# Expert dispatch through scratch arrays in HBM in place of one-hot matmuls, in a two-layer encoder on one core

## The chip, the cores and the metric

The kernel runs on one NeuronCore of a Trainium2 chip. The metric is the time of one execution on the device, in microseconds (us). The engines are TensorE (PE, with its weight loads shown as PEld), VectorE (DVE), ScalarE (ACT), GpSimd (POOL) and SyncE (SP); SP, ACT and POOL have a queue each from which they issue DMAs, and 16 DMA engines carry them out.

## The reference

Two layers over 256 tokens of width 1024. Each layer has a token mixer (latent attention, spatial gating, memory cross-attention) and a channel mixer, and a final RMSNorm follows. The channel mixer of layer 0 is a dense SwiGLU; that of layer 1 sends each token to the best 2 of 8 experts. The change touches the second:

```python
def moe_swiglu(h, w_router, w1, w3, w2):
    logits = (h @ w_router).astype(jnp.float32)
    top_v, top_i = lax.top_k(logits, TOP_K)            # TOP_K = 2
    wts = jax.nn.softmax(top_v, axis=-1)
    combine = jnp.sum(jax.nn.one_hot(top_i, N_EXPERTS) * wts[..., None], axis=-2)
    out = jnp.zeros_like(h)
    for e in range(N_EXPERTS):                         # 8 experts, inner width 3584
        out = out + combine[..., e:e + 1] * swiglu(h, w1[e], w3[e], w2[e])
    return out
# then x = rmsnorm(x + moe_swiglu(rmsnorm(x, g_ffn), ...), g_final)
```

## The kernel before

All weights are f32 and stream from HBM once. They come in pieces of 128 x 2048 (1 MB), through seven slots of `raw`, which SP fills; SP waits for a slot until VectorE has split its last piece. ScalarE rounds each piece to fp32r (`whi`, line 1289 for experts, 1077 before them), VectorE takes the difference (`wlo`, lines 1737 and 1379), into three slots each. TensorE multiplies in three products, high by high, high by low, low by high (`acc3`, line 586). The slot of piece i of `whi` is free when the matmuls of piece i - 3 are done.

An expert is a job of 128 slots, one per token that chose it; a second round of jobs (`JOBS` is 16) exists for experts with more than 128 tokens and is skipped by a flag if there is none. A job runs over seven blocks of 512 inner columns. Block b has w1(b), w3(b) and, one block later, down(b), that is w2: 42 pieces in all, six per block. The silu of the w1 result is taken by ScalarE, the product with the w3 result by VectorE (`g32_m`), TensorE transposes it (`hidden_T`, line 941), ScalarE and VectorE split it into `yT_hi` (line 1296) and `yT_lo` (line 1745), and down(b) accumulates into banks 4 and 5. Each engine's order of work is written by hand. The order of the splits is placed by `job_room(name)`: before a wait for the group `name`, ScalarE and VectorE first split every piece whose slot is free before that group.

Between two jobs TensorE does, in this order: down(5), `gather` half 0 for the next expert, `hidden_T(6)`, `gather` half 1, down(6), the scatter, and then, in the next job, w1(0), w3(0) and two transposes of `sel`. The gather (line 909) multiplies the split tokens `hn_part` by a one-hot matrix `sel` (tokens by slots), which VectorE makes by comparing `iota_cap` with the rank of each token (line 1706, in block 1 of the job before). ScalarE and VectorE scale and split the result into `hselT` (lines 1272 and 1717). The scatter (line 984) splits the result of down(6) into `y_part` (lines 1320 and 1771) and multiplies by `selT`; VectorE adds it to `x_sb` with the combine weight (line 1781). For the first expert there is a gather of its own (`gather0`) ahead of the loop, after the router. After the last expert ScalarE squares `x_sb` (line 1090) and VectorE applies the final norm (from line 1366, last line 1796).

The names in the trace are those of the memory: `yT` holds gated_m and hselT, `hT` holds y_part, sel and selT, `mT` holds hn_part, `pbuf` the silu and its product.

## Time and profile before

| | us |
|---|---|
| median of 3 runs | 1769.61 (1767.46 to 1770.31) |
| span of the profiled execution | 1767.0 |
| TensorE busy | 1702.2 (96%) |
| TensorE weight loads busy | 1477.5 (84%) |
| VectorE busy | 1320.6 (75%) |
| ScalarE busy | 1087.9 (62%) |
| GpSimd busy | 7.1 |
| DMA | 471.31 MB, mean 267 GB/s |

The span goes from the first to the last instruction of the profiled execution; the time of a run also holds what lies around it, and the profiled execution's time is known only as this span. The eight experts run from about 741 to 1755 us. Matmuls are pipelined and their ends are modelled, so the distance between starts tells what a matmul costs, not its duration.

### The profile page before, as it was taken

Reading aid. Unit: us, or ns where it says so; the run is one execution under the profiler, and the core shown is the slowest. Engines: PE = TensorE matmul, PEld = TensorE weight load, DVE = VectorE, ACT = ScalarE, POOL = GpSimd, SP = SyncE. Lnnn points to the kernel's source line nnn. Section 1 sums busy time; section 2 is a strip of 40 time slices with the busy share of each in tenths; the row PEclk is TensorE's granted clock in tenths of the full one; section 3 lists DMA queues with packets and bytes.
Section 4 is the critical chain, followed back from the end, with each engine's and each line's share of the span. In section 5 each row is a group of like instructions: output and inputs, shape, how many; then the busy total and the mean of one; then the engine's idle time right before and its main releaser. Section 6 shows DMA issues by size and latency. Waiting matters only on the chain.

```text
span 1767.0 us, 25160 instructions
## 1 busy us (share of the span) xinstructions
PE 1702.2 (96%) x9470; PEld 1477.5 (84%) x9470; DVE 1320.6 (75%) x1331; ACT 1087.9 (62%) x1039; POOL 7.1 (0%) x37
## 2 busy tenths in 40 slices
PE   7999998999999999799999999999999999999996
PEld 6989998999898999688788788788788788887885
DVE  7555566555655556588888898888888888988887
ACT  5544544343453544477777777777776777777775
POOL 1000000000000000000000000000000000000000
PEclk9999998999999999699999999999999999999999
DMA  8533448553663344499899899899899899998993
GB/s 279 181 120 120 144 159 272 189 181 96 195 191 120 120 130 161 173 360 381 302 373 379 301 373 377 302 368 374 301 371 377 287 371 352 330 375 316 359 382 127
DMA packets 237634, 471.31 MB, mean 267 GB/s; under 512 B 7590, under 2 KB 73712, under 8 KB 237568
## 3 DMA queue, kind: packets, MB, share of 16 engines
q1 hardware_dynamic: 235664, 468.22, 74.8%
q10 hardware_dynamic: 1648, 2.10, 0.4%
q8 instruction: 45, 0.74, 0.2%
q0 software_dynamic: 256, 0.08, 0.0%
q14 instruction: 21, 0.17, 0.0%
HBM read 469.33 MB, written 1.05 MB: 266 GB/s over the span
## 4 chain that ended last, share of the span: by engine, by line
PE 91%; DVE 4%; issue 2%; ACT 2%; DVEq 0%; DMA 0%; ACTq 0%; SPq 0%
PE bank L586 82%; PE bank L576 3%; PE bank L941 1%; PE bank L909 1%; DVE wlo L1737 1%; DVE x_sb L1781 1%; PE bank L802 1%; PE bank L628 1%; PE bank L773 1%; ACT yT_hi L1272 1%; PE bank L755 0%; DVE yT_lo L1745 0%; DVE hT_lo L1401 0%; ACT hT_hi L1320 0%; DMA hn<-in_mem 0%
## 5 line engine op out<-in xcount | busy, mean ns | idle before, releaser
L1737 DVE TENSOR_TENSOR wlo<-raw,whi 128x2048 fp32r<-128x2048 f32 x336 | 766.9, 2288 | 104.4 <-ACT whi L1289 103.4
L1289 ACT ACTIVATE whi<-raw 128x2048 fp32r<-128x2048 f32 x336 | 643.7, 1918 | 208.5 <-PE bank L586 208.3
L586 PE MATMUL bank<-whi,yT_hi 128*128 128x512 f32 x1428 | 564.8, 395 | 11.7 <-DVE yT_lo L1745 8.6
L586 PE MATMUL bank<-whi,yT_lo 128*128 128x512 f32 x1428 | 558.0, 391 | 0.0
L586 PE MATMUL bank<-wlo,yT_hi 128*128 128x512 f32 x1428 | 558.0, 391 | 0.0
L1379 DVE TENSOR_TENSOR wlo<-raw,whi 128x2048 fp32r<-128x2048 f32 (+3 forms) x107 | 235.6, 2205 | 189.7 <-ACT whi L1077 189.5
L586 PEld LDWEIGHTS bank<-whi,yT_hi 128*128 128x128 f32 x1428 | 268.9, 188 | 72.3 <-DVE wlo L1737 16.0
L586 PEld LDWEIGHTS bank<-whi,yT_lo 128*128 128x128 f32 x1428 | 268.9, 188 | 57.5
L586 PEld LDWEIGHTS bank<-wlo,yT_hi 128*128 128x128 f32 x1428 | 269.1, 188 | 52.6
L1077 ACT ACTIVATE whi<-raw 128x2048 fp32r<-128x2048 f32 (+3 forms) x107 | 197.6, 1848 | 125.2 <-PE bank L586 111.8
L586 PE MATMUL bank<-hT_hi,whi 128*128 128x256 f32 x848 | 244.4, 288 | 2.1 <-DVE mT_lo L1401 1.3
L586 PE MATMUL bank<-hT_lo,whi 128*128 128x256 f32 x848 | 240.6, 284 | 0.0
L586 PE MATMUL bank<-hT_hi,wlo 128*128 128x256 f32 x848 | 240.6, 284 | 0.0
L586 PEld LDWEIGHTS bank<-hT_hi,whi 128*128 128x128 f32 x848 | 163.4, 193 | 3.7 <-issue 3.1
L586 PEld LDWEIGHTS bank<-hT_lo,whi 128*128 128x128 f32 x848 | 163.4, 193 | 1.1 <-issue 0.5
L586 PEld LDWEIGHTS bank<-hT_hi,wlo 128*128 128x128 f32 x848 | 163.3, 193 | 0.0
L1184 ACT ACTIVATE cT<-bank,half_gate 128x256 f32<-128x256 f32 x48 | 22.6, 470 | 59.3 <-PE bank L586 59.3
L1306 ACT ACTIVATE pbuf<-bank 128x512 f32<-128x512 f32 x56 | 33.6, 599 | 40.5 <-PE bank L586 40.4
L1200 ACT ACTIVATE pbuf<-bank,nmax 128x256 f32<-128x256 f32 x48 | 22.4, 471 | 53.6 <-DVE nmax L1564 53.6
L586 PE MATMUL bank<-yT_hi,whi 128*128 128x256 f32 x192 | 55.3, 288 | 0.0
L586 PE MATMUL bank<-yT_hi,wlo 128*128 128x256 f32 x192 | 54.3, 283 | 0.0
L586 PE MATMUL bank<-yT_lo,whi 128*128 128x256 f32 x192 | 54.3, 283 | 0.0
(235 smaller groups left out, 1568.8 us busy)
## 6 DMA issues: line engine op xcount, KB each, us to landing
raw<-in_moe_w SPq DMA_DIRECT2D x338, 1024.0 KB, 7.2
raw<-in_w_in SPq DMA_DIRECT2D x36, 1024.0 KB, 5.3
raw<-in_dense_w SPq DMA_DIRECT2D x30, 1024.0 KB, 5.3
raw<-in_w_br SPq DMA_DIRECT2D x12, 1024.0 KB, 5.1
raw<-in_w_mkv SPq DMA_DIRECT2D x8, 1024.0 KB, 6.4
raw<-in_w_out SPq DMA_DIRECT2D x8, 1024.0 KB, 5.1
raw<-in_w_in SPq DMA_DIRECT2D x4, 768.0 KB, 7.2
raw<-in_w_uq SPq DMA_DIRECT2D x4, 576.0 KB, 5.2
```

Source lines behind the costliest of these rows:

```text
L576: ins = nc.tensor.matmul(bank, lhs(k), rhs(k), start=(k == 0), stop=(k == n - 1))
L586: ins = nc.tensor.matmul(bank, lhs(a, k), rhs(b, k), start=(start and k == chunks[0] and a + b == 0), stop=(stop and k == chunks[-1] and a ...
L628: ins = nc.tensor.transpose(b[:, a:a + P], hn[:, t, tok(2 * n + c)], ident[:, :])
L773: ins = nc.tensor.transpose(b[:, a:a + P], prob[:, nth % 2, t, tok(kt)], ident[:, :])
L802: ins = nc.tensor.matmul(b[:, t * SEQ:(t + 1) * SEQ], qT[0:QK, h, tok(t)], kT[0:QK, h, :], start=True, stop=True)
L1077: nc.scalar.activation(whi[:, m % SPLIT, 0:floats(n)], raw[:, pieces[n][1], 0:floats(n)], ACT.Copy).then_inc(hi_ready, 1)
L1184: nc.scalar.activation(sig[:, u % 2, :], b[:, 0:SEQ], ACT.Tanh, scale=0.5, bias=half_gate[:, c:c + 1]).then_inc(tanh_ready, 1)
L1200: ins = nc.scalar.activation(prob[:, nth % 2, t, :], b[:, t * SEQ:(t + 1) * SEQ], ACT.Exp, scale=XS if kind == "ms" else QS, bias=nmax[:, ...
L1289: nc.scalar.activation(whi[:, (E0 + i) % SPLIT, :], raw[:, i % RAW, :], ACT.Copy).then_inc(hi_ready, 1)
L1306: free(nc.scalar.activation(silu_m[:, b_ % 2, :], b[:, :], ACT.Silu), ("e1", b_))
L1379: V.tensor_tensor(wlo[:, m % SPLIT, 0:size], raw[:, pieces[n][1], 0:size], whi[:, m % SPLIT, 0:size].bitcast(F32), ALU.subtract).then_inc( ...
L1737: V.tensor_tensor(wlo[:, s, :], raw[:, i % RAW, :], whi[:, s, :].bitcast(F32), ALU.subtract).then_inc(lo_ready, 1)
```

## The change

Layer 1's tokens go to their slots through memory. Two scratch arrays in HBM are added: `rows_by_slot` (17 x 128 rows of 1024 floats) and `y_by_slot` (16 x 128). VectorE turns the rank of each token at each of its two experts into the number of a slot (`slot_i`). GpSimd scatters the normalised tokens `hn` with four indirect DMAs (two token tiles by two choices, 128 rows of 4 KB each) into `rows_by_slot`. Per job ScalarE loads the next expert's 128 rows in one DMA, in block 1, TensorE transposes them with eight plain transposes in the two places where the gather halves were, and ScalarE stores the result of the job in one DMA. After the last job GpSimd fetches each token's two result rows with four indirect DMAs, and VectorE adds them with the two weights. The scatter, `sel`, `selT` and the split copies of `hn` and of the result are gone. Since rows of unused slots would otherwise be read unset, 25 DMAs of 512 KB on SP's queue write zeros into the scratch arrays, two after each of the first w1 and w3 pieces of layer 0's dense mixer.

```diff
-            inside += [("gather", 0, 7), ("eT", nblk - 1, 0), ("gather", 1, 6), ("ey", 0, 4), ("ey", 1, 5)]
-            inside += [("scatter", n, n) for n in range(4)]
+            inside += [("rows", 0, 7), ("eT", nblk - 1, 0), ("rows", 1, 6), ("ey", 0, 4), ("ey", 1, 5)]
...
+        row_in_slot = cqkv[:, :, :].rearrange("p t c -> p (t c)")[:, 0:D]
+        y_slot = sgv[:, :]
+        picked = [hn, pbuf[:, :].rearrange("p (t c) -> p t c", t=T)]
+        rows_by_slot = nc.dram_tensor("rows_by_slot", [JOBS + 1, CAP, D], F32, kind="Internal").ap()
+        y_by_slot = nc.dram_tensor("y_by_slot", [JOBS, CAP, D], F32, kind="Internal").ap()
...
         def _(pool):
...
+            pool.wait_ge(slots_known, 1)
+            pool.wait_ge(zeroed, 16 * (JOBS + 1 + JOBS - NE))
+            for t in range(T):
+                pool.wait_ge(hn_ready, T * (3 * DEPTH - 1) + t + 1)
+                for n in range(2):
+                    nc.gpsimd.indirect_dma_start(
+                        out=rows_by_slot.rearrange("j s d -> (j s) d"),
+                        out_offset=bass.IndirectOffsetOnAxis(ap=slot_i[:, n, t:t + 1], axis=0),
+                        in_=hn[:, t, :], in_offset=None).then_inc(dispatched, 16)
+
+            pool.wait_ge(all_stored, 1)
+            for t in range(T):
+                for n in range(2):
+                    nc.gpsimd.indirect_dma_start(
+                        out=picked[t][:, n, :], out_offset=None, in_=y_by_slot.rearrange("j s d -> (j s) d"),
+                        in_offset=bass.IndirectOffsetOnAxis(ap=slot_i[:, n, t:t + 1], axis=0)).then_inc(picked_in[t], 16)
...
-            def gather(name, n, j):
+            def slot_rows_T(name, n, j):
 
                 b = claim(name, j)
                 for c in range(4):
-                    for t in range(T):
-                        for a in range(2):
-                            ins = nc.tensor.matmul(b[:, c * CAP:(c + 1) * CAP], hn_part[a][:, t, tok(4 * n + c)],
-                                                   sel[:, t, :], start=(t + a == 0), stop=(t + a == T))
+                    ins = nc.tensor.transpose(b[:, c * CAP:(c + 1) * CAP], row_in_slot[:, tok(4 * n + c)], ident[:, :])
                 mark(ins, name)
 
-            pe.wait_ge(hn_lo, T)
-            pe.wait_ge(sel_ready, 1)
+            pe.wait_ge(slots_moved, 16)
             for n in range(2):
-                gather(("gather0", l, n), n, 0)
+                slot_rows_T(("rows0", l, n), n, 0)
...
-                    if b_ == 0:
-                        b = claim(("selT", 0), j)
-                        for t in range(T):
-                            ins = nc.tensor.transpose(b[:, tok(t)], sel[:, t, :].bitcast(F32), ident[:, :])
-                        mark(ins, ("selT", 0))
...
-                pe.wait_ge(sel_ready, j + 2)
-                gather(("gather", 0), 0, j)
+                pe.wait_ge(slots_moved, 32 * j + 32)
+                slot_rows_T(("rows", 0), 0, j)
                 hidden_T(NM - 1)
-                gather(("gather", 1), 1, j)
+                slot_rows_T(("rows", 1), 1, j)
                 down(NM - 1)
-
-                read(pe, ("selT", 0), j)
-                for n in range(2):
-                    read(pe, ("ey", n), j)
-                    for t in range(T):
-                        b = claim(("scatter", 2 * n + t), j)
-                        for a in range(2):
-                            ins = nc.tensor.matmul(b[:, :], selT[:, t, :], y_part[a][:, n * HALF:(n + 1) * HALF],
-                                                   start=(a == 0), stop=(a == 1))
-                        mark(ins, ("scatter", 2 * n + t))
...
         def _(sp):
...
+                for empty in to_zero.pop(key, []):
+                    sp.wait_ge(consts, N_CONST)
+                    sp.dma_start(empty.rearrange("s (r c) -> s r c", c=SEQ),
+                                 zeros[:, :].unsqueeze(1).broadcast_to([P, D // SEQ, SEQ])).then_inc(zeroed, 16)
...
         def _(act):
...
-            for t in range(T):
-                nc.scalar.activation(hn_part[0][:, t, :], hn[:, t, :], ACT.Copy).then_inc(hn_hi, 1)
...
+            act.wait_ge(dispatched, 16 * 2 * T)
+            act.dma_start(row_in_slot, rows_by_slot[0]).then_inc(slots_moved, 16)
...
+                    if b_ == 1:
+
+                        act.dma_start(row_in_slot, rows_by_slot[1:][j]).then_inc(slots_moved, 16)
                 hidden_hi(NM - 1)
                 for n in range(2):
-                    rows_T(("gather", n), n, j)
+                    rows_T(("rows", n), n, j)
                 hi_parts(job_room(("ey", 0)))
-                for n in range(2):
-                    b = full(act, ("ey", n), j)
-                    nc.scalar.activation(y_part[0][:, n * HALF:(n + 1) * HALF], b[:, :], ACT.Copy).then_inc(ey_hi, 1)
+                act.wait_ge(slots_moved, 32 * j + 32)
+                b = full(act, ("ey", 0), j)
+                ins = nc.scalar.activation(y_slot[:, 0:HALF], b[:, :], ACT.Copy)
+                free(ins, ("ey", 0))
+                for n in range(2):
+                    read(act, ("ey", n), j)
+                act.dma_start(y_by_slot[j], y_slot).then_inc(slots_moved, 16)
                 hi_parts(PER_E + EARLY)
...
+            act.wait_ge(slots_moved, 16 * (2 * NE + 1))
+            act.sem_inc(all_stored, 1)
+            for t in range(T):
+                act.wait_ge(x_final, t + 1)
+                for n in range(2):
+                    square(x_sb[:, t, n * HALF:(n + 1) * HALF], HALF, 6 + 2 * t + n, y_slot)
...
         def _(dve):
...
-            for p in range(JOBS // NE):
-                ins = V.tensor_scalar(rank[:, :, p * NE:(p + 1) * NE], rk, -1.0 - p * CAP, None, ALU.add)
-            link(ins)
+            over = place[:, :, :]
+            link(V.tensor_scalar(over, rk, float(CAP), float((NE - 1) * CAP), ALU.is_gt, ALU.mult))
+            link(V.scalar_tensor_tensor(out=over, in0=rk, scalar=-1.0, in1=over, op0=ALU.add, op1=ALU.add))
+            link(V.scalar_tensor_tensor(out=over, in0=iota_e[:, :].unsqueeze(1).broadcast_to([P, T, NE]),
+                                        scalar=float(CAP), in1=over, op0=ALU.mult, op1=ALU.add))
+            for n in range(2):
+                link(V.tensor_tensor(hot[:, n, :, :], hot[:, n, :, :], over, ALU.mult))
+            link(V.tensor_reduce(slot_f[:, :, :], hot[:, :, :, :], AX_X, ALU.add))
+            V.tensor_copy(slot_i[:, :, :], slot_f[:, :, :]).then_inc(slots_known, 1)
...
-                lo_parts(job_room(("gather", 1)))
-                for n in range(2):
-                    b = full(dve, ("ey", n), j)
-                    dve.wait_ge(ey_hi, 2 * j + (n + 1))
-                    part = [v[:, n * HALF:(n + 1) * HALF] for v in y_part]
-                    free(V.tensor_tensor(part[1], b[:, :], part[0].bitcast(F32), ALU.subtract), ("ey", n))
...
+                lo_parts(job_room(("rows", 1)))
+                dve.wait_ge(slots_moved, 32 * j + 32)
+                b = full(dve, ("ey", 1), j)
+                free(V.tensor_copy(y_slot[:, HALF:], b[:, :]), ("ey", 1))
                 lo_parts(PER_E + EARLY)
...
+            for t in range(T):
+                dve.wait_ge(picked_in[t], 32)
+                for n in range(2):
+                    ins = V.scalar_tensor_tensor(out=x_sb[:, t, :], in0=picked[t][:, n, :],
+                                                 scalar=gap[:, 3 - n, t:t + 1], in1=x_sb[:, t, :],
+                                                 op0=ALU.mult, op1=ALU.add)
+                    if n == 0:
+                        link(ins)
+                ins.then_inc(x_final, 1)
```

## Rows read from the trace of the kernel before

**Rows 1.** The page's chain of work that ended last, shares by engine.

```profile
PE 91%; DVE 4%; issue 2%; ACT 2%; DVEq 0%; DMA 0%; ACTq 0%; SPq 0%
```

**Rows 2.** Two experts' stretches: us; busy PE, PEld, DVE, ACT, POOL; PEclk; DMA; GB/s.

```profile
875.05:1001.28 126.23, 124.29 (x575) 102.45 (x575) 109.74 (x75) 93.56 (x70) 0.00 (x0) 1.00 0.95 349
1253.67:1381.44 127.77, 125.85 (x575) 103.58 (x575) 109.73 (x75) 93.53 (x70) 0.00 (x0) 0.99 0.94 345
```

**Rows 3.** Timeline of the seam at 982 us: start, duration, engine, line, idle before.

```profile
981.95 0.22 PE L909 MATMUL bank<-hT_hi,mT_hi 128*128 128x128 f32 x1
...
982.15 1.92 ACT L1289 ACTIVATE whi<-raw 128x2048 fp32r<-128x2048 f32 x1 [0.80 <-PE bank L586]
...
983.69 0.62 PE L941 MATMUL bank<-ident,pbuf 128*128 128x128 f32 x4
...
984.10 2.29 DVE L1737 TENSOR_TENSOR wlo<-raw,whi 128x2048 fp32r<-128x2048 f32 x1 [0.42 <-ACT whi L1289]
...
986.31 0.68 DVE L1745 TENSOR_TENSOR yT_lo<-bank,yT_hi 128x512 fp32r<-128x512 f32 x1
...
987.12 0.50 PE L586 MATMUL bank<-whi,yT_hi 128*128 128x512 f32 x1 [1.08 <-DVE yT_lo L1745]
...
992.44 0.39 PE L586 MATMUL bank<-whi,yT_lo 128*128 128x512 f32 x1
...
993.48 1.28 ACT L1289 ACT_TABLE_LOAD   x1
...
995.28 0.39 PE L586 MATMUL bank<-whi,yT_hi 128*128 128x512 f32 x1
...
1001.28 0.50 PE L586 MATMUL bank<-whi,yT_hi 128*128 128x512 f32 x1 [0.37 <-DVE wlo L1737]
```

**Rows 4.** Timeline: DMA issues on the queues of GpSimd and ScalarE.

```profile
5.72 0.92 POOL L534 DMA_DIRECT2D wrt<-in_w_router  x1
...
40.36 0.42 ACTq L1137 DMA_DIRECT2D hn<-in_w_s  x1
```

**Rows 5.** Stretches with an idle or sparse TensorE: columns as in rows 2.

```profile
267.40:272.10 4.70, 0.01 (x1) 0.01 (x1) 3.46 (x15) 2.52 (x3) 0.00 (x0) 0.80 1.06 380
482.40:485.60 3.20, 1.84 (x17) 1.63 (x16) 1.72 (x4) 1.97 (x6) 0.00 (x0) 1.00 0.81 300
...
1360.50:1365.70 5.20, 4.12 (x38) 3.98 (x36) 4.78 (x4) 4.61 (x10) 0.00 (x0) 1.00 1.03 374
1365.70:1369.30 3.60, 3.60 (x9) 2.82 (x10) 1.92 (x8) 0.09 (x1) 0.00 (x0) 0.53 1.04 392
```

**Rows 6.** Timeline between the router and the first expert.

```profile
732.75 0.17 DVE L1694 SCALAR_TENSOR_TENSOR logits<-bank,mask 128x16 f32<-128x16 f32 x1 [0.33 <-PE bank L900]
...
737.85 1.14 ACT L1272 ACTIVATE yT_hi<-bank,cols 128x128 fp32r<-128x128 f32 x4 [7.80 <-PE bank L909]
...
739.09 1.13 DVE L1717 SCALAR_TENSOR_TENSOR yT_lo<-bank,cols,yT_hi 128x128 fp32r<-128x128 f32 x4 [5.03 <-ACT yT_hi L1272]
...
741.02 0.73 PE L586 MATMUL bank<-whi,yT_hi 128*128 128x512 f32 x1
```

**Rows 7.** DMA issues: queue, count, size of each, median us to landing.

```profile
out<-hn SPq DMA_DIRECT2D x2, 512.0 KB, 2.7
...
wrt<-in_w_router POOLq DMA_DIRECT2D x1, 32.0 KB, 7.1
```

**Rows 8.** Timeline of the end, from the last down-projection on.

```profile
1745.93 0.49 PE L586 MATMUL bank<-whi,yT_hi 128*128 128x512 f32 x1 [1.07 <-DVE yT_lo L1745]
...
1758.19 0.63 ACT L1090 ACTIVATE pbuf<-x_sb 128x512 f32<-128x512 f32 x1
...
1759.03 0.16 DVE L1366 TENSOR_TENSOR nr<-sumsq 128x2 f32<-128x2 f32 x1 [1.18 <-ACT pbuf L1090]
...
1761.39 2.48 DVE L1796 SCALAR_TENSOR_TENSOR hn<-x_sb,rin,mkT 128x1024 f32<-128x1024 f32 x2
```

**Rows 9.** A stretch of the dense mixer of layer 0: columns as in rows 2.

```profile
300.00:325.00 25.00, 25.00 (x169) 23.03 (x168) 15.85 (x16) 9.21 (x8) 0.00 (x0) 1.00 0.56 174
```

More of the change, by code:

```diff
@@ L121, in plan_psum @@
             take(("rank", l), bank=6)
-            take(("gather0", l, 0), bank=7)
-            take(("gather0", l, 1), bank=6)
+            take(("rows0", l, 0), bank=7)
+            take(("rows0", l, 1), bank=6)
             start = list(used)
@@ L259, in build @@
         mask = sb("mask", [P, T, NE])
-        comb = sb("comb", [P, T, JOBS + 8])
-        rank = sb("rank", [P, T, JOBS + 8])
-        cur = sb("cur", [P, 2, T])
+        zeros = sb("zeros", [P, SEQ])
+        place = sb("place", [P, T, NE])
+        slot_f = sb("slot_f", [P, 2, T])
+        slot_i = sb("slot_i", [P, 2, T], I32)
         most = sb("most", [P, 2])
@@ L307, in build @@
         logT = qxT[0:NE, 0, :]
-        hn_part = [v[:, :, :].rearrange("p k s -> p (k s)").rearrange("p (t c) -> p t c", t=T) for v in mT]
         gf_row = mkT[:, :, :].rearrange("p k s -> p (k s)")
@@ L355, in build @@
         flag_ready = sem("flag_ready")
-        ey_hi = sem("ey_hi")
+        zeroed = sem("zeroed")
+        slots_known = sem("slots_known")
+        dispatched = sem("dispatched")
+        slots_moved = sem("slots_moved")
+        all_stored = sem("all_stored")
+        picked_in = [sem(f"picked_in{t}") for t in range(T)]
+        x_final = sem("x_final")
         router_hi = sem("router_hi")
         router_lo = sem("router_lo")
-        hn_hi = sem("hn_hi")
-        hn_lo = sem("hn_lo")
         y_hi = sem("y_hi")
-        cur_ready = sem("cur_ready")
-        sel_ready = sem("sel_ready")
         y_final = sem("y_final")
@@ L930, in up @@
                         if name == "e1" and b_ == 0:
-                            read(pe, ("gather", half), j - 1)
+                            read(pe, ("rows", half), j - 1)
                         ins = acc3(b[:, :], lambda a, k: hselT[a][:, half, tok(k)], lambda a, k: w[a][:, k, :],
@@ L1003, in _ @@
             last_in = {}
+            empties = [rows_by_slot[i] for i in range(JOBS + 1)] + [y_by_slot[i] for i in range(NE, JOBS)]
+            to_zero = {(w, 0, b): empties[4 * b + 2 * i:4 * b + 2 * i + 2] for i, w in enumerate(("w1", "w3"))
+                       for b in range(ND)}
             def wait_slot(slot, scratch):
@@ L1329, in _ @@
                     expert(j)
-            for n in range(4):
-                read(act, ("scatter", n), overflow * (JOBS - NE) + (NE - 1))
-                half_square(n % 2, n // 2)
+                act.wait_ge(slots_moved, 16 * (2 * JOBS + 1))
+            act.wait_ge(slots_moved, 16 * (2 * NE + 1))
[4 more added lines that the diff above has]
+                    square(x_sb[:, t, n * HALF:(n + 1) * HALF], HALF, 6 + 2 * t + n, y_slot)
         @block.vector
@@ L1654, in _ @@
                         free(V.tensor_tensor(part[1], g, part[0].bitcast(F32), ALU.subtract), ("up", l, c))
-            for t in range(T):
-                dve.wait_ge(hn_hi, t + 1)
-                V.tensor_tensor(hn_part[1][:, t, :], hn[:, t, :], hn_part[0][:, t, :].bitcast(F32),
-                                ALU.subtract).then_inc(hn_lo, 1)
             l = DEPTH - 1
@@ L1683, in _ @@
             link(V.tensor_tensor(gap[:, 2, :], gap[:, 1, :], gap[:, 3, :], ALU.mult))
-            for t in range(T):
-                link(V.tensor_scalar(comb[:, t, 0:NE], hot[:, 0, t, :], gap[:, 3, t:t + 1], None, ALU.mult))
-                link(V.scalar_tensor_tensor(out=comb[:, t, 0:NE], in0=hot[:, 1, t, :], scalar=gap[:, 2, t:t + 1],
-                                            in1=comb[:, t, 0:NE], op0=ALU.mult, op1=ALU.add))
-            for p in range(1, JOBS // NE):
-                ins = V.tensor_copy(comb[:, :, p * NE:(p + 1) * NE], comb[:, :, 0:NE])
-            link(ins)
             b = full(dve, ("rank", l))
@@ L1720, in rows_T @@
                 free(ins, name)
-            V.tensor_copy(cur[:, 0, :], rank[:, :, 0]).then_inc(cur_ready, 1)
-            dve.wait_ge(cur_ready, 1)
-            select(0)
             for n in range(2):
-                rows_T(("gather0", l, n), n, 0, n + 1)
+                rows_T(("rows0", l, n), n, 0, n + 1)
             def expert(j):
@@ L1755, in expert @@
                     free(V.tensor_tensor(g32_m[:, b_ % 2, :], silu_m[:, b_ % 2, :], b[:, :], ALU.mult), ("e3", b_))
[L1756 to L1762 removed]
                 hidden_lo(NM - 1)
                 for n in range(2):
[L1765 to L1782 removed]
+                    rows_T(("rows", n), n, j, 2 * j + (n + 3))
+                lo_parts(job_room(("rows", 1)))
+                dve.wait_ge(slots_moved, 32 * j + 32)
+                b = full(dve, ("ey", 1), j)
+                free(V.tensor_copy(y_slot[:, HALF:], b[:, :]), ("ey", 1))
                 lo_parts(PER_E + EARLY)
```

46 lines of the change are left out of this document (5 added, 41 removed).

## The prediction

> **What bounds the kernel now.** I read first the chain of work that ended last: 91% of the span is TensorE [rows 1]. So time goes away only where TensorE stops waiting or does less, and a removed matmul counts only where nothing else was the later one. Next the stretches of the expert phase, one per expert: 126.23 us each, with VectorE busy 110 and ScalarE 94 us of it, and the DMA engines at 0.95 [rows 2]. These are close seconds: at a place where TensorE does less, one of them can be what it waits for.
>
> Inside an expert TensorE runs without gaps. The change touches the seam between two experts, so I followed the seam at 982 us in order of time, in the timeline of TensorE, VectorE and ScalarE [rows 3]. The reader is to see three things there. First, the gather starts at 981.95 (call it G) and the last down-projection of the expert, down(6), starts at 987.12, 5.17 us later, released by VectorE's yT_lo. Second, that release does not descend from the gather: ScalarE splits a weight piece at 982.15 (1.92 us, freed by the matmuls that end before G), VectorE splits its low part at 984.10 (2.29 us), then makes yT_lo at 986.31 (0.68 us). The gather lies in the shadow of this. Third, after the last matmul of down(6) (992.44) comes the scatter and only at 995.28 the next expert's first up-projection w1(0); w3(0) then waits for a low part and starts at 1001.28. From G to w3(0): 19.33 us.
>
> **Per seam: what goes.** The 32 gather matmuls give way to eight transposes. A gather half is 16 matmuls, from 981.95 to the hidden transpose at 983.69, 1.74 us; four transposes take at most the 0.62 us of that row [rows 3]. TensorE does at least 2 x 1.12 = 2.2 us less. I cost this at nothing: the split of one weight piece on ScalarE and VectorE still ends at the same distance from G, so down(6) still starts at G + 5.17. What hid work before is now an idle TensorE of some 4 us. If this cover were not there the gain would be another 2.2 us at each of eight seams (rival C).
>
> What does go is the scatter with its waits: w1(0) can follow down(6) at 992.67, one matmul step of 0.23 us after 992.44, instead of 995.28. But then the splits are late next. VectorE copies half of the result, 0.68 us by the row of yT_lo, from about 992.95 to 993.6; only then may ScalarE issue the store of the result, 0.42 us by an issue on its queue [rows 4]; then its table load, 1.28 us, the next piece, 1.92 us, and VectorE's low part, 2.29 us: 993.65 + 0.42 + 1.28 + 1.92 + 0.05 + 2.29 = 999.6. So w3(0) starts at 999.65 and not 1001.28: 1.63 us. The transposes of sel behind w3(0) go too; they are two short transposes, at most 0.31 us by half of the hidden transpose's row; I count 0.17, as the ScalarE chain behind them (silu, next piece) is about as tight. That makes 1.8 us for each of the seven seams that have a next expert: -12.6 us. Bounds: nothing, if the store's issue and its wait are longer by that much, and 2.6 us per seam (995.28 - 992.67) if no split is late: 0 to -18.
>
> The copies, the selection on VectorE inside the expert and the new load of 512 KB on ScalarE's queue lie where TensorE has no gap; I cost them at nothing, their cover being the 2.7 us of matmuls per piece against 1.92 and 2.29 us of splitting. Uncovered, the issue would cost 0.42 us for each of eight experts.
>
> **Per seam: what the idle TensorE brings.** Clock rows [rows 5]: TensorE idle from 267.4 to 272.1 had a granted clock of 0.80 over that stretch, so it fell to the lower level, 1.2 GHz, within it. A 3.2 us stretch of transposes and short idling at 482.4 kept 1.00. At the seam of 1360.5 the clock was 1.00 through gather and wait and then 0.53 over 1365.7 to 1369.3, the first matmuls of down(6); the other seams kept it. That one seam made its expert 127.77 us instead of 126.23 [rows 2], 1.54 us. So the seam stands at the edge already, with 32 gather matmuls in it. With eight transposes and about 4 us of nothing it is nearer to the 267.4 row than to the 482.4 row, and I take a fall at all eight seams: 8 x 1.54 less the 1.54 that is in the trace, +10.8 us. Bounds: -1.5 (never) and, if the low stretch lasts 1.5 times as long, +17. The Trainium skill (TensorE: Matmul & The Clock Gate, section "Why this matters for your kernels") warns that idle gaps between bursts of matmuls bring the half rate back; by it the fall comes at each seam, which is the upper reading of the same rows, 1783 us against 1771 without a fall.
>
> **The way in.** The rank is read at 732.75 by VectorE [rows 6]. Some nine small dependent operations of 0.17 us and a wait each (0.2) turn it into slots: 734.55. Then GpSimd issues four indirect DMAs of 128 rows, 512 KB each. No row shows one. Its dearest direct issue took 0.92 us and landed after 7.1 us, behind a loaded queue; a quiet 512 KB transfer lands in 2.7 us [rows 4, 7]. Lower bound 4 x 0.92 with the last 2.7 behind it, 6.4 us; upper bound four of 7.1 one after the other, 28 us. The DMA engines are idle there, so I take the lower: 740.95. Then ScalarE issues the load of the first expert's rows, 3.5 us (2.7 plus issue and the two semaphores): 744.5. Four transposes at the low clock, 0.8 us (an estimate between the row's 0.62 and twice it), ScalarE 1.14, VectorE 1.13 and three hand-overs: 748.0, where w1(0) started at 741.02 [rows 6]: +7.0 us (to +29). Removed there are the copies of hn into two parts, which lay beside other work: nothing. The Trainium skill (DMA: Bandwidth & Descriptors, section "Anatomy of one DMA") fits 2.0 us plus bytes over 436 GB/s to a DMA of GpSimd. By it one takes 3.2 us, an estimate, and four in sequence 12.8 us in place of 6.4.
>
> **The way out.** down(6) of the last expert starts at 1745.93 [rows 8]; its result is stored by the issue 6.5 us later (993.6 less 987.12), 1752.4, landed 2.7 us later, 1755.1, and 0.4 us of hand-overs to GpSimd. Two indirect gathers for the first token tile: 1.84 us of issue and 2.7, 1760.05; the second two 1.84 later, 1761.9. VectorE adds two scaled rows per tile, 1.24 us each (half of the pair at 1761.39) with hand-overs 2.65: the first tile ends at 1762.7, the second at 1765.35. Two squares, each 0.84 us (1758.19 to 1759.03): 1767.0, where the norm's chain started at 1759.03: +8.0 us (to about +29 with 7.1 us for each gather). From there to the end nothing changes.
>
> **The clearing in layer 0.** 25 transfers of 512 KB, 13.1 MB, go through SP's queue between the dense weights. There the DMA engines stood at 0.56 for 174 GB/s [rows 9]; 13.1 MB over some 110 us add 119 GB/s, about 0.4 of share. Together 0.95: I cost it at nothing; with no cover it would be 13.1 MB at 350 GB/s, 37 us.
>
> **Sum.** -12.6 + 10.8 + 7.0 + 8.0 = +13.2 us on the profiled span of 1767.0, which is 2.6 us under the median of 1769.61 (what lies outside the first and last instruction). I move the median: 1782.8.
>
> **Rivals.** B, the clock holds: -12.6 - 1.5 + 15.0 = +0.9, 1770.5. For it: seven of eight seams kept the clock, and the 482.4 row. Against it: less work is left in the seam. C, faster: down(6) starts as soon as the hidden transpose is through, so that the gather was on the path after all; then 8 x 2.2 more go and the clock holds: 0.9 - 17.6 = -16.7, 1753. It decides if yT_lo is made before the low part of the piece; the order of the two VectorE rows speaks against it. D, the indirect DMAs are serial and long: from 7.1 us each, 22 us more on the way in and 21 on the way out, 1826; at half of that surcharge 1804. For it: the GpSimd DMA of the rows took 7.1 us to land [rows 7]; against it, the queues were loaded then. E, the clearing delays the first dense weights: up to 37 us, 1820.
>
> **Chances.** Forecast 0.52 (own range 1775 to 1792), B 0.22, C 0.07, D 0.14, E 0.05. The time is the forecast's, 1783. From 1766 to 1800 leaves out C, the far parts of D and E, somewhat under 2 in 10. A measurement of this kernel tells about 0.2% (3.5 us) from no change. Faster is C and the quarter of B with the smallest ends: 0.13. Within is the most of B: 0.16. Slower is the rest: 0.71.
>
> **What would show it.** In the profile after: down(6) still about 5.2 us after the last matmul of down(5), with TensorE idle for 4 us of it (if 2.5 us, C); the granted clock of down(6) near 0.5 at most seams (if 1.00, B); w3(0) some 12.6 us after down(6) starts, where it was 14.2, when the clock holds; w1(0) of the first expert some 15 us after the rank is read, where it was 8.3; some 20 us from the landing of the last result to the end (if far more, D); no wait for dense weights at 276 us. Wrong would be the prediction above all by the clock and by the length of an indirect DMA.

## The result, and the profile after

The changed kernel took 1792.48 us (median of 4 runs, 1789.83 to 1793.75), the kernel before 1769.96 us beside it (1767.46 to 1771.40): ratio 1.0126 (95% interval 1.0114 to 1.0138), slower by 22.5 us. The forecast was slower by 13.2. The profiled spans are 1790.6 and 1767.0 us, 23.6 apart. A seam is the stretch between two experts; a period is the time from the first matmul of down(6) in one seam to that in the next. Cut at the same instructions of both traces, the difference lies here:

| stretch | before | after | difference |
|---|---|---|---|
| start to the reading of the ranks | 732.75 | 733.71 | +0.96 |
| ranks to the first w1(0) (the way in) | 8.27 | 16.83 | +8.56 |
| first w1(0) to the first down(6) | 119.87 | 121.07 | +1.20 |
| seven periods, down(6) to down(6) | 885.04 | 885.65 | +0.61 |
| last down(6) to the end (with the way out) | 21.07 | 33.34 | +12.27 |

The first line is no effect of the change. The same matmul at 245 us, ahead of the clearing, starts at 245.45 before and 246.81 after; in runs of the two kernels and their variants it lay between 245.3 and 247.0 with and without clearing. From there to the ranks it is 487.30 us before and 486.90 after.

**The seam.** This is the timeline of the changed kernel's first seam, in TensorE, ScalarE and VectorE (start, duration, engine, line, operation, idle time before it and what ended it); it answers to [rows 3].

```profile
866.44 0.60 PE L920 MATMUL bank<-ident,cqkv 128*128 128x128 f32 x4
866.64 1.92 ACT L1289 ACTIVATE whi<-raw 128x2048 fp32r<-128x2048 f32 x1 [0.80 <-PE bank L599]
...
868.59 2.29 DVE L1727 TENSOR_TENSOR wlo<-raw,whi 128x2048 fp32r<-128x2048 f32 x1 [0.42 <-ACT whi L1289]
...
870.80 0.68 DVE L1735 TENSOR_TENSOR yT_lo<-bank,yT_hi 128x512 fp32r<-128x512 f32 x1
...
871.61 0.49 PE L599 MATMUL bank<-whi,yT_hi 128*128 128x512 f32 x1 [3.69 <-DVE yT_lo L1735]
...
879.01 0.69 DVE L1752 COPY sgv<-bank 128x512 f32<-128x512 f32 x1 [5.47 <-PE bank L599]
...
879.92 0.38 ACTq L1322 DMA_DIRECT2D y_by_slot<-sgv  x1
880.85 1.28 ACT L1289 ACT_TABLE_LOAD   x1 [2.24 <-issue]
...
882.14 3.71 ACT L1289 ACTIVATE whi<-raw 128x2048 fp32r<-128x2048 f32 x2
884.09 4.50 DVE L1727 TENSOR_TENSOR wlo<-raw,whi 128x2048 fp32r<-128x2048 f32 x2 [2.19 <-ACT whi L1289]
...
886.43 0.50 PE L599 MATMUL bank<-whi,yT_hi 128*128 128x512 f32 x1 [1.37 <-DVE wlo L1727]
```

The gather's 32 matmuls are gone, and down(6) still starts 5.17 us after the seam's first transpose, at 871.61, by the same chain as before (ScalarE splits a weight piece at 866.64, VectorE its low part at 868.59, then yT_lo). TensorE now idles 3.69 us where it idled 1.08. All eight seams read so, to 0.01 us. Further down, w3(0) starts at 886.43, released by a low part whose chain begins with the store: VectorE's copy ends at 879.70, the store is issued at 879.92, the table load starts at 880.85, the split at 882.14.

The granted clock in the columns of [rows 2] (the third from the right), for the idle stretch, the first 5 us of down(6) in the first and the last seam, and the first 10 us of the first w1(0); it answers to [rows 5].

```profile
867.90:871.60 3.70, 0.01 (x1) 0.00 (x0) 3.28 (x4) 3.20 (x10) 0.00 (x0) 1.00 1.04 395
871.60:876.60 5.00, 4.99 (x15) 3.96 (x16) 1.95 (x8) 0.40 (x1) 0.00 (x0) 0.66 0.86 317
...
1757.30:1762.30 5.00, 5.00 (x16) 4.04 (x17) 1.90 (x8) 0.63 (x1) 0.00 (x0) 0.71 0.02 3
750.50:760.50 10.00, 9.96 (x31) 7.94 (x32) 5.61 (x6) 6.15 (x4) 0.00 (x0) 0.69 0.31 105
```

TensorE is idle at 1.00, which is 2.4 GHz, and then works at a mix of that and 1.2 GHz: 15 or 16 matmuls start in 5 us where an undisturbed down(6) has 22 (e1 below). It fell at all eight seams of this execution (0.76 to 0.79 over the first 7 us of each).

**The way in**, from the ranks to w1(0); it answers to [rows 6]:

```profile
733.71 0.17 DVE L1687 SCALAR_TENSOR_TENSOR logits<-bank,mask 128x16 f32<-128x16 f32 x1 [1.19 <-PE bank L913]
...
735.71 1.06 POOL L551 DMA_INDIRECT rows_by_slot<-hn,slot_i  x1 [727.49 <-DVE slot_i L1698]
737.07 0.98 POOL L551 DMA_INDIRECT rows_by_slot<-hn,slot_i  x1 [0.30 <-issue]
...
739.61 0.95 POOL L551 DMA_INDIRECT rows_by_slot<-hn,slot_i  x1 [0.31 <-issue]
743.70 0.34 ACTq L1275 DMA_DIRECT2D cqkv<-rows_by_slot  x1
746.96 1.97 PE L920 MATMUL bank<-ident,cqkv 128*128 128x128 f32 x8 [13.36 <-DMA cqkv<-rows_by_slot]
...
750.54 0.79 PE L599 MATMUL bank<-whi,yT_hi 128*128 128x512 f32 x1 [1.62 <-DVE yT_lo L1710]
```

Four issues of about 1 us with 0.30 us between them, the last landed 4.1 us after its start, and then a second trip to bring the rows back: TensorE waits 13.36 us.

**The way out**, from the last store on; it answers to [rows 8]:

```profile
1765.31 0.36 ACTq L1322 DMA_DIRECT2D y_by_slot<-sgv  x1
1769.04 0.99 POOL L559 DMA_INDIRECT hn<-y_by_slot,slot_i  x1 [1028.47 <-ACTq L1335]
...
1772.83 0.94 POOL L559 DMA_INDIRECT pbuf<-y_by_slot,slot_i  x1 [0.30 <-issue]
1775.57 2.60 DVE L1766 SCALAR_TENSOR_TENSOR x_sb<-hn,gap,x_sb 128x1024 f32<-128x1024 f32 x2 [8.29 <-DMA hn<-y_by_slot,slot_i]
...
1778.39 2.60 DVE L1766 SCALAR_TENSOR_TENSOR x_sb<-pbuf,gap,x_sb 128x1024 f32<-128x1024 f32 x2 [0.21 <-DMA pbuf<-y_by_slot,slot_i]
...
1782.61 0.16 DVE L1372 TENSOR_TENSOR nr<-sumsq 128x2 f32<-128x2 f32 x1 [1.61 <-ACT sgv L1091]
```

**The landings** (DMA issues of the page: queue, count, size where the page gives it, median us from issue to landing); they answer to [rows 7]:

```profile
rows_by_slot<-hn,slot_i POOLq DMA_INDIRECT x4, 3.7
hn<-y_by_slot,slot_i POOLq DMA_INDIRECT x2, 4.8
pbuf<-y_by_slot,slot_i POOLq DMA_INDIRECT x2, 5.5
```

### The profile page after: what moved, and what is told of

Read it like the earlier page. It is cut to its first block, busy times and chain, and to the rows that moved or that the text cites. A ratio compares the mean times of both kernels' runs of the same rounds, so it can differ in the third digit from the quotient of the medians.

```text
span 1790.6 us, 24470 instructions
## 1 busy us (share of the span) xinstructions
PE 1671.0 (93%) x9174; PEld 1444.7 (81%) x9174; DVE 1292.0 (72%) x1258; ACT 1076.6 (60%) x1021; POOL 14.9 (1%) x43
## 4 chain that ended last, share of the span: by engine, by line
issue 58%; PE 37%; DVE 2%; DMA 1%; ACT 1%; POOL 0%; SPq 0%; DVEq 0%; POOLq 0%; ACTq 0%
PE bank L599 31%; PE bank L589 3%; PE bank L815 1%; PE bank L641 1%; PE bank L786 1%; DMA raw<-in_dense_w 1%; PE bank L768 0%; DVE wlo L1385 0%; ACT whi L1078 0%; DMA pbuf<-y_by_slot,slot_i 0%; DVE hT_lo L1407 0%; DMA hn<-in_mem 0%; POOL rows_by_slot L551 0%; PE bank L630 0%; PE bank L710 0%
## 5 line engine op out<-in xcount | busy, mean ns | idle before, releaser
L599 PE MATMUL bank<-whi,yT_hi 128*128 128x512 f32 x1428 | 570.7, 400 | 43.6 <-DVE yT_lo L1735 29.6
```

Source lines behind the costliest of these rows:

```text
L599: ins = nc.tensor.matmul(bank, lhs(a, k), rhs(b, k), start=(start and k == chunks[0] and a + b == 0), stop=(stop and k == chunks[-1] and a ...
```

## The experiments

The theory after the result: the seams lose what the scatter's removal gives because the idle TensorE loses its clock; that idle stretch exists because ScalarE and VectorE work on a weight piece before the hidden rows; the rest of the loss is the two round trips at the ends. The main rival: the seams lose to the new store and loads, and the order of the splits makes no difference. Each experiment was timed four, five or (e4) eight times with the kernel before beside it on the same chip. e1 to e4, e5 to e8 and e9 to e11 ran on three different chips, so between these groups the ratios to the kernel before compare better than the times. A period is the mean of seven in the profiled execution, unless more is said.

| kernel | us, median (range) | ratio to before (95%) | down(6) after seam start | period |
|---|---|---|---|---|
| before | 1769.2 to 1770.2 | 1 | 5.17 | 126.21 (six of seven) |
| after | 1792.48 (1789.83 to 1793.75) | 1.0126 (1.0114, 1.0138) | 5.17 | 126.52 |
| e1, after, filled seam | 1778.71 (1776.84 to 1779.79) | 1.0051 (1.0037, 1.0065) | 5.10 | 124.91 |
| e2, after, hidden rows first | 1757.77 (1757.35 to 1760.01) | 0.9932 (0.9918, 0.9945) | 2.52 | 122.32 |
| e3, before, hidden rows first | 1758.25 (1757.01 to 1758.95) | 0.9932 (0.9919, 0.9946) | 3.93 | 124.93 |
| e4, before, results by HBM | 1775.54 (1770.93 to 1778.80) | 1.0032 (1.0021, 1.0042) | 5.17 | 124.84 to 126.66 |
| e5, after, cleared later | 1791.27 (1790.57 to 1793.95) | 1.0132 (1.0112, 1.0152) | 5.17 | 126.49 |
| e6, after, plain DMAs | 1790.22 (1789.01 to 1790.38) | 1.0120 (1.0102, 1.0138) | 5.17 | 126.52 |
| e7, after, store by GpSimd | 1789.63 (1787.25 to 1790.24) | 1.0116 (1.0096, 1.0135) | 5.17 | 126.17 |
| e8, after, hidden between | 1746.70 (1744.02 to 1747.59) | 0.9871 (0.9852, 0.9890) | 0.79 | 121.06 |
| e9, before, hidden between | 1758.02 (1757.57 to 1759.80) | 0.9937 (0.9923, 0.9950) | 3.52 | 125.02 |
| e10, after, first rows by matmul | 1781.65 (1780.08 to 1784.28) | 1.0071 (1.0057, 1.0084) | 5.17 | 126.35 |
| e11, after, e5 + e8 + e10 | 1739.74 (1736.85 to 1740.57) | 0.9829 (0.9815, 0.9842) | 0.79 | 120.99 |

**e1: fill the idle stretch.**

```
 slot_rows_T(("rows", 1), 1, j)
+w = e_weight("w2", NM - 1, 0)[0]
+for i in range(FILL):                             # FILL is 13
+    nc.tensor.matmul(banks[3][:, :], w[:, 0, 0:P], w[:, 0, 0:HALF], start=True, stop=True)
 down(NM - 1)
```

> The changed kernel with 13 extra matmuls of 128x512 in each seam, between the second group of row transposes and the last down stretch; they use the high half of weight piece 40, write a PSUM bank whose content nobody reads, and leave the output as it is. Theory (the clock falls because TensorE idles 3.69 us in each seam): 13 x 0.227 us = 2.95 us of extra work fit into the idle stretch, down(6) starts where it did (5.17 us after the seam's first transpose), the granted clock stays at 1.00 in down(6), and each of 8 seams gives back 1.5 to 1.7 us: 1792.5 - 8 x 1.6 = about 1780 us (1778 to 1783). Rival (the clock falls for another reason, such as the store or the row load that run there): the clock still reads 0.76 to 0.78 behind the seam and the time stays at 1792, or above it where the extra matmuls run slowly.

13.8 us went, as the theory said. Timeline of e1's first seam, then the granted clock over gap and down(6) (columns as above):

```profile
864.34 3.23 PE L983 MATMUL bank<-whi 128*128 128x512 f32 x13
...
868.21 0.50 PE L600 MATMUL bank<-whi,yT_hi 128*128 128x512 f32 x1 [0.64 <-DVE yT_lo L1739]
```

```profile
863.10:868.20 5.10, 4.47 (x26) 3.57 (x24) 4.68 (x4) 4.46 (x10) 0.00 (x0) 1.00 1.05 384
868.20:873.20 5.00, 4.99 (x22) 4.13 (x23) 2.03 (x8) 1.92 (x2) 0.00 (x0) 1.00 0.87 324
```

Work that nobody needs makes the kernel faster: down(6) starts at the same place and runs at 1.00. The fall is worth 126.52 - 124.91 = 1.61 us a seam; the store and the loads are all still there, so they alone are not its cause. The two profiled executions lie 15.5 us apart: 11.3 of these are in the seven periods and 0.8 behind the last down(6); 2.0 lie ahead of the ranks and 1.4 in the first expert, where the two kernels do the same (see e10).

**e2: the hidden rows ahead of the split; e3: the same in the kernel before.** VectorE is changed in the same way.

```
 def hidden_hi(b_):
-    hi_parts(job_room(("eT", b_)))
+    hi_parts(job_room(("eT", b_)) - (b_ == NM - 1))
...
 hidden_hi(NM - 1)
+hi_parts(job_room(("eT", NM - 1)))
```

> The changed kernel with one move on ScalarE and VectorE: in the last block of an expert the hidden rows (yT_hi, yT_lo) are copied before weight piece 42 is split, not behind it. Theory (down(6) waits for ScalarE's split of piece 42 and what follows it, which is why the gather's removal gave nothing): hidden rows are ready about 2.5 us earlier, down(6) starts 2.6 to 2.8 us after the seam's first transpose in place of 5.17, TensorE idles 1.2 us in place of 3.69, and the clock no longer falls: 8 x (2.5 + 1.6) = 33 us off, about 1760 us (1756 to 1766). If the clock falls all the same: 1792.5 - 20 = 1772. Rival (the split of piece 42 sets the next expert's first matmuls, so what is won ahead is lost again as a wait of w1(0) on wlo): 1785 to 1792.

> Control: the same move of the hidden rows ahead of piece 42 in the kernel before, which still gathers by matmul. Theory: the one-hot gather ends 3.87 us after the seam's start and down(6) began at 5.17, so only 1.3 us a seam can be won: 1770 - 8 x 1.3 = 1759.5 us (1757 to 1763). With the changed kernel at about 1760 under the same move, the change would then be worth nothing either way. Rival (the gather was hidden under other work that also delays down(6), so that nothing is won here): 1769 to 1771.

Both came out as the theory said. The first matmul of down(6) in e2 (first fence), and in e3 behind the last one of the gather (second):

```profile
868.98 0.49 PE L599 MATMUL bank<-whi,yT_hi 128*128 128x512 f32 x1 [1.05 <-DVE yT_lo L1736]
```

```profile
861.44 0.28 PE L909 MATMUL bank<-hT_hi,mT_lo 128*128 128x128 f32 x1
861.55 0.45 PE L586 MATMUL bank<-whi,yT_hi 128*128 128x512 f32 x1
```

In e2 VectorE's order alone still sets down(6), 2.65 us earlier than in the changed kernel; in e3 the gather's own matmuls run up to it and nothing is idle. One move is worth 34.7 us in the changed kernel and 11.0 in the kernel before, and the two then stand level (1757.77 and 1758.25). With the splitting chain out of the way the gather's removal does show: down(6) starts 1.41 us sooner in e2 than in e3.

**e4: the results' half alone.** The kernel before with the scatter matmuls, selT and the weights of combination taken out, and the store, the pick-up and the final sums of the change put in.

```
-inside += [("scatter", n, n) for n in range(4)]
...
+act.dma_start(y_by_slot[j], y_slot).then_inc(slots_moved, 16)
```

> The kernel before with the results' half of the change alone: rows are still gathered by one-hot matmuls, results go to HBM and are picked up at the end by indirect DMAs; only the half of the scratch that the overflow jobs would use is cleared (4 MB). Theory (the ends cost, the seams give a little): way out +10.5 us, clearing a few tenths, 7 seams x -0.95 us for the scatter, no fall of the clock as TensorE idles only 1.3 us in a seam: 1770 + 10.5 - 6.7 = about 1774 us (1771 to 1777). Rival (the store and the later splits cost in every seam, and the low clock is theirs): 1782 to 1788.

The time fits; one reason does not. No fall of the clock was expected, as TensorE idles little here (1.08 us in the trace), and three of eight seams had one. The first 5 us of down(6) in two seams of e4:

```profile
986.20:991.20 5.00, 5.00 (x15) 3.95 (x16) 1.93 (x8) 0.45 (x2) 0.00 (x0) 0.66 0.85 313
1237.60:1242.60 5.00, 4.97 (x22) 4.16 (x23) 1.96 (x8) 2.07 (x3) 0.00 (x0) 1.00 1.01 370
```

Gather and wait are the same to 0.01 us in the seams that fell and in those that held, so this seam is on the edge, as the one fall in eight of the kernel before already said [rows 5]; runs from 1770.9 to 1778.8 would fit a number of falls that changes from run to run, which was not counted. Behind seams that held, three of four periods are 124.83 to 124.97; the first is 125.29, where w3(0) waits 0.3 us longer. That gives the scatter's removal by itself: 126.21 - 124.9 = 1.3 us, the same as by e1.

**e5: the clearing among the second layer's gate weights.**

```
-to_zero = {(w, 0, b): empties[4 * b + 2 * i:4 * b + 2 * i + 2] for i, w in enumerate(("w1", "w3"))
-           for b in range(ND)}
+later = [("gate", 1, n, f) for n in (1, 2, 0) for f in range(4)] + [("out", 1, 0, 0)]
+to_zero = {key: empties[2 * i:2 * i + 2] for i, key in enumerate(later)}
```

> The changed kernel with the 25 clearing transfers issued behind the second layer's gate weights in place of the first layer's dense weights, where the DMA engines were at 1.05 to 1.08 of their time. Theory (the clearing costs 0.96 us by the time the ranks are read, because it delays the dense weights): the ranks are read about 1 us earlier and the time is 1791.5 us (1790 to 1793). Rival (the clearing costs nothing and the 0.96 us come from elsewhere, or it costs the same among the gate weights): no shift of the ranks, 1792.5 us.

The time and the earlier ranks (732.61) look like the theory and are not: e5 was already 1.44 us ahead at the matmul of 245 us, before any clearing, and from there to the ranks takes 487.24 us against the changed kernel's 486.90. The 1.2 us between the medians are within the spread. The theory of 0.96 us falls, and the clearing costs nothing by the ranks. It isn't hidden, though. By the table of waits ScalarE stood 4.2 us for dense weights before and 9.5 us after. TensorE at the start of the dense mixer before (first fence) and after (second):

```profile
272.09 3.68 PE L628 MATMUL bank<-ident,hn 128*128 128x128 f32 x16 [4.69 <-DVE hn L1386]
276.50 0.55 PE L586 MATMUL bank<-hT_hi,whi 128*128 128x256 f32 x1 [0.73 <-DVE hT_lo L1401]
```

```profile
275.02 3.67 PE L641 MATMUL bank<-ident,hn 128*128 128x128 f32 x16 [6.26 <-DVE hn L1392]
279.43 0.36 PE L599 MATMUL bank<-hT_hi,whi 128*128 128x256 f32 x1 [0.73 <-DVE hT_lo L1407]
```

The clearing delays the weights and TensorE by 1.57 us. But the first dense matmuls then run at 1.00 (0.36 us each) where those before ran at 0.50 for 3 us (0.55), and within 48 matmuls the 1.57 us are given back; from the first dense matmul to the first one of layer 1, at 485.60 and 486.93, it takes 209.10 and 207.50 us. The clock is up in all seven traces that write all 25 transfers there, and at 0.50 in the five that write none there. The longer wait alone is not the reason. e4 writes 8 transfers there, waits as long, is delayed by 1.71 us and still starts at 0.50, so that it gets nothing back (209.58 us):

```profile
273.97 3.67 PE L643 MATMUL bank<-ident,hn 128*128 128x128 f32 x16 [6.41 <-DVE hn L1396]
278.37 0.55 PE L601 MATMUL bank<-hT_hi,whi 128*128 128x256 f32 x1 [0.73 <-DVE hT_lo L1411]
```

What brings the clock up there stays open.

**e6: plain DMAs** to and from fixed slots, at the scatter ahead of the experts (shown) and at the four pick-ups. The kernel leaves the routing of tokens out; the bytes that move are the same.

```
-nc.gpsimd.indirect_dma_start(
-    out=rows_by_slot.rearrange("j s d -> (j s) d"),
-    out_offset=bass.IndirectOffsetOnAxis(ap=slot_i[:, n, t:t + 1], axis=0),
-    in_=hn[:, t, :], in_offset=None).then_inc(dispatched, 16)
+nc.gpsimd.dma_start(rows_by_slot[4 * t + 2 * n], hn[:, t, :]).then_inc(dispatched, 16)
```

> The changed kernel with a plain DMA from the same queue for each of the 8 indirect ones: the 4 stores of rows and the 4 loads of results go to and from fixed slots, so the routing of tokens is left out. Theory (the price of the ends is the round trip: issue, landing, the row load behind it, the store ahead of it, not the indirection): way in and way out each get at most 2 us shorter, 1788.5 to 1792 us. Rival (the indirection is the price: descriptors for single rows, made one DMA after the other): 8 us or more go, 1784 us or less.

```profile
735.70 2.16 POOL L551 DMA_DIRECT2D rows_by_slot<-hn  x4 [727.61 <-DVE slot_i L1693]
742.74 0.33 ACTq L1270 DMA_DIRECT2D cqkv<-rows_by_slot  x1
```

That is the way in of e6: four plain issues take 2.16 us instead of 4.85, but the row load behind them leaves only 0.94 us sooner: 7.51 us after the cast that makes slot_i (735.23 to 742.74), where it was 8.45 (735.25 to 743.70). On the way out 0.88 us go (from the last store's issue to the first sum 9.38 instead of 10.26). The indirection is worth 0.9 us at each end; the rest is the round trip. The rival falls.

**e7: the store issued by GpSimd**, which waits for both halves of the result in ScalarE's place.

```
-act.dma_start(y_by_slot[j], y_slot).then_inc(slots_moved, 16)
+nc.gpsimd.dma_start(y_by_slot[j], y_slot).then_inc(y_stored, 16)
```

> The changed kernel with the stores of results issued by GpSimd, so that ScalarE no longer waits for VectorE's copy and the issue before it goes on to the next expert's splits. Theory (the scatter's removal saved 0.95 us a seam in place of 1.63 because the store and its wait hold up whi(2), and w3(0) waits 1.37 us for it): this wait shrinks by 1.0 to 1.37 us in 7 seams, 7 to 9.6 us, and the last store leaves 1 to 2 us later: 1792.5 - 8.5 + 1.5 = about 1785.5 us (1783 to 1788). Rival (VectorE's wlo of the pieces before is what is late, not ScalarE): w3(0) waits as before, 1792 to 1794.

2.9 us instead of 7. The same seam in e7:

```profile
878.48 3.73 ACT L1306 ACTIVATE whi<-raw 128x2048 fp32r<-128x2048 f32 x2
...
885.46 5.50 ACT L1306 ACTIVATE whi<-raw 128x2048 fp32r<-128x2048 f32 x3
887.40 4.49 DVE L1741 TENSOR_TENSOR wlo<-raw,whi 128x2048 fp32r<-128x2048 f32 x2 [2.47 <-ACT whi L1306]
889.75 0.50 PE L616 MATMUL bank<-whi,yT_hi 128*128 128x512 f32 x1 [0.74 <-DVE wlo L1741]
```

The 1.37 us wait at w3(0) is gone, so the store did hold up the splits; but 0.74 us of it come back one piece later, where ScalarE has stood in line for silu's input and its table. All waits of TensorE for wlo in the experts go from 12.4 to 8.3 us, and the stretch from the last down(6) to the end grows from 33.34 to 34.42. The theory named the wait rightly and overlooked the next one. The rest is the clock: at an equal fall a period is 125.93 to 126.00, 0.6 us less than in the changed kernel, but two of the eight seams fell for longer (0.50 over the first 5 us, periods of 126.62 and 126.73), and the last did not fall, after the same idle time:

```profile
1753.28 0.49 PE L616 MATMUL bank<-whi,yT_hi 128*128 128x512 f32 x1 [3.70 <-DVE yT_lo L1749]
```

```profile
1753.28:1758.28 5.00, 5.00 (x22) 4.16 (x23) 1.94 (x8) 1.95 (x2) 0.00 (x0) 1.00 0.01 3
```

So an idle stretch of 3.7 us does not bring the fall every time: over the changed kernel and the four variants that keep this seam (e5, e6, e7, e10) it did at 39 of 40 seams.

**e8: the hidden rows transposed between the halves of down(5); e9: the same in the kernel before.** ScalarE and VectorE as in e2 and e3, and on TensorE:

```
 for half in range(2):
+    if b_ == NM - 2 and half == 1:
+        hidden_T(NM - 1)
...
 slot_rows_T(("rows", 0), 0, j)
-hidden_T(NM - 1)
 slot_rows_T(("rows", 1), 1, j)
```

> The changed kernel with the last block's hidden rows transposed between the two halves of down(5) in place of behind the first group of row transposes, and copied ahead of the split of piece 41. Theory (the seam's idle stretch comes only from the order of the hidden rows): the 1.05 us that are still idle in e2 go too, 8 x 1.05 = 8.4 us off 1757.8, about 1749.5 us (1747 to 1753). Rival (the splits bound the seam, so that w1(0) and w3(0) wait longer for wlo by what is won): 1756 to 1758.

> Control for e8: the kernel before with the same order (last hidden rows transposed between the halves of down(5), copied ahead of the split of piece 41). Theory (once the hidden rows are ready, the one-hot gather itself fills TensorE from down(5) to down(6), with no idle stretch left that could go): no gain over the move of e3, 1758 us (1756.5 to 1759.5). The change would then be worth 1746.7 - 1758 = -11 us in this order, with its sign turned round. Rival (idle stretches remain in the seam before as well): 1750 us or less.

e8 gained more than expected (11.1 us on e2 in place of 8.4, at 1.26 us a period; another 2.49 us lie ahead of the first down(6), where its clock was also higher, 0.83 against 0.69 in e2, for no reason that the change gives). e9 gained nothing on e3, as expected. The seam of e8:

```profile
862.26 0.60 PE L950 MATMUL bank<-ident,pbuf 128*128 128x128 f32 x4
...
864.12 0.69 DVE L1737 TENSOR_TENSOR yT_lo<-bank,yT_hi 128x512 fp32r<-128x512 f32 x1
...
865.46 1.03 PE L920 MATMUL bank<-ident,cqkv 128*128 128x128 f32 x8
```

yT_lo is made before the seam begins, and down(6) follows the eight transposes at once. In this order the change is worth 1758.02 - 1746.70 = 11.3 us (11.7 by the ratios, as the two ran on different chips): its sign turns with the place of one transpose, its copies and one split.

**e10: the first expert's rows by matmul**, with sel and the two parts of hn of the kernel before (the loops are left out of the cut); **e11: all together.**

```
-act.wait_ge(dispatched, 16 * 2 * T)
-act.dma_start(row_in_slot, rows_by_slot[0]).then_inc(slots_moved, 16)
+pe.wait_ge(sel_ready, 1)
+ins = nc.tensor.matmul(b[:, c * CAP:(c + 1) * CAP], hn_part[a][:, t, tok(4 * n + c)],
+                       sel[:, t, :], start=(t + a == 0), stop=(t + a == T))
```

> The changed kernel with the first expert's rows gathered by one-hot matmuls as before, so that no round trip through HBM stands ahead of w1(0); the other experts' rows still come from the scratch array, behind the first expert's first block. Theory (8.56 us of the loss are this round trip): the way in goes back to 8.3 to 8.8 us in place of 16.83, 1792.5 - 8.2 = about 1784.3 us (1782.5 to 1786.5). Rival (the scatter, now beside the first expert's weights, delays them or the second expert's rows): 1787 to 1792.

> The changed kernel with e5, e8 and e10 together: later clearing, hidden rows between the halves of down(5), first rows by matmul. Theory (three separate costs, which add up): 1746.7 - 1.1 - 8.2 = about 1737.4 us (1735.5 to 1740). Rival (they share a cover, so that one takes back what another gives): 1742 or more.

e10 gained 10.8 us where 8.2 were expected (9.7 by the ratios, as the two ran on different chips). From the ranks to w1(0) it takes 7.93 us (-8.90), and the first 10 us of w1(0), in the first row here, have the clock at 0.81 where the changed kernel had 0.69 and the kernel before 0.82, so that the first stretch to down(6) is 119.97 and not 121.07 us. The second row is the same stretch of e1.

```profile
742.20:752.20 10.00, 10.00 (x38) 8.10 (x38) 5.62 (x6) 8.59 (x10) 0.00 (x0) 0.81 0.35 121
```

```profile
748.50:758.50 10.00, 9.96 (x37) 8.12 (x38) 5.60 (x6) 7.42 (x6) 0.00 (x0) 0.83 0.28 105
```

That looks as if the gather ahead of w1(0) brought the clock up, but the runs do not show it. e1 has the changed kernel's way in, without a gather, and its clock was 0.83 and its stretch 119.67 us. Over all traces the clock there was 0.69 to 0.83 with the round trip and 0.76 to 0.87 with the gather, so the 1.1 us can be chance. e11 is 30.4 us faster than the kernel before (ratio 0.9829) and 52.7 faster than the changed one. Its 7.0 us on e8 are less than the 9.3 expected, of which 1.1 were e5's and never there. The profiled executions of the two lie 9.5 us apart, 8.98 of it on the way in; runs of the same kernel spread over 3.6 and 3.7 us, so the costs add up as far as this shows.

## Why the forecast held, and where it did not

The time is half a microsecond above the forecast's own range (1775 to 1792). Its path was right, three of its terms were mis-sized, and one held by luck.

- **The gather's removal, at nothing: held.** down(6) stayed at 5.17 us to 0.01 in eight seams, TensorE idled 3.69 us. The shadow was named rightly, and e2 shows that it could be lifted by one move.
- **The clock falls at all eight seams: held.** 1.61 us a seam by e1 against 1.54. It was a choice between two outcomes of a seam on the edge, as the forecast said, and not a certainty: e4 falls at three of eight seams, and e7's last seam held after the same 3.70 us of idling.
- **The scatter's removal, 1.8 us a seam: mis-sized.** It was 1.3 (e1, e4). w3(0) came 13.21 us after down(6) in e1, 0.95 less than before, not 1.63: between the end of VectorE's copy and the table load lie 1.15 us (879.70 to 880.85) and not one issue of 0.42; two hand-overs were left out. The other 0.35 come behind w3(0), where 0.17 had been counted. e7 shows that the store is the cause and that a second limit stands 0.74 us behind it. Over seven seams 3.5 us.
- **The way in, +7.0: +8.56.** Slots and row load as forecast. The four DMAs took 7.99 us (735.71 to 743.70) and not 6.4: 0.30 us between issues was left out, and the last landed 4.1 us after its start. By the Trainium skill (DMA: Bandwidth & Descriptors, section "Anatomy of one DMA"), whose fit gives an estimate of 3.2 us for one, one alone is near its landing of 3.7 us in this trace. Four in sequence would take 12.8 us, also an estimate by that fit; the trace does not bear it out, as they overlap.
- **The first expert's low clock: not forecast, +1.2 us.** That this is an effect of the change is not shown: e1 has the same way in and its first stretch is 119.67 us, less than the 119.87 before.
- **The way out, +8.0: +11.4** (e1, where the last clock fall is out: the norm's chain starts 24.53 us after down(6), before 13.10). Of the 3.4 us, 2.3 are the first pair of pick-ups: 6.86 us from the first issue to the first sum (6.53 in the changed kernel), not 4.54, as landings were 4.2 us and more and not 2.7, which was a plain store's row. The rest are the last store's own landing (3.2 us in e1, not 2.7), the wait for the second pair, and hand-overs.
- **The clearing, at nothing: right sum by luck, wrong reason.** The cover was not there: ScalarE waited 9.5 us for dense weights instead of 4.2, where the forecast had named no such wait as the sign that it was right. A higher clock, which the forecast did not count on, gave the delay back; in e4 it did not. Rival E's delay was there, but as 1.57 us of the up to 37 that it allowed.

The misses of the terms add up to 3.5 + 1.6 + 3.4 = 8.5 us, and to 9.7 us with the first expert's 1.2; 22.5 - 13.2 = 9.3 were missing. They are mostly of one kind: a chain through DMAs and semaphores was costed by its instructions, and the time between them left out. The largest single piece, the 2.3 us of the pick-ups, is a landing taken from the row of another kind of DMA. Of the rivals, D (indirect DMAs serial and long) is out by e6 and the landings; B by the clock; C needed the other order of two rows, and got it in e2, where the gather's removal shows and the clock holds.

## What to carry to other kernels

Work taken out of the shadow of another chain gives nothing, and the hole that it leaves can cost the clock (here 1.61 us a seam): find what ends the hole, and move that first. A round trip through HBM is cheap between stages, where it can be issued ahead, and dear at the two ends, where nothing covers it (here 8.6 and 11.4 us); e11 keeps the matmuls there for the first expert alone. Compare a stretch between two instructions of its own, not its position from the start, which at 245 us differed by up to 1.6 us between executions of the same code. Read the clock of a stretch in several executions before an edit is credited with it.

## What the runs showed of the hardware

- A trip of 512 KB in 128 rows by an indirect DMA of GpSimd: about 0.95 to 1.06 us of issue, 0.30 us to the next, landing after 3.7 us (to HBM, median) and 4.8 to 5.5 us (from HBM, medians). A plain one from the same queue is issued in 0.54 us; four of each differ by 0.9 us at the end.
- Matmuls whose result nobody reads (13 a seam, a row of 3.23 us) kept the granted clock at 1.00 behind them and made each seam 1.61 us shorter.
- The same seam, to 0.01 us, fell to the lower level in three of eight cases and held in the others (e4). A seam with 3.70 us of idling fell in seven of eight and held in one (e7).
- After a longer wait for weights the clock of the following stage was higher in seven traces (1.00 after 6.16 to 6.56 us, against 0.50 after 4.7 us, over its first 3 us) and not in an eighth (0.50 after 6.41 us, e4).
